# Splitting all four row blocks of a weight unit into lead and rest in a mixture-of-experts stage

## What was changed

The fourth row block of each half is split into lead and rest like the others, so no product of the 128 main rows reads the loaded weights directly (the 32 extra rows still do). Casts and subtractions cover 2048 instead of 1536 columns, and those of the tokens and activations 512 instead of 384. In a half, TensorE does the four lead-by-lead products, then four by the rest of the weights, then four by the rest of the tokens, with a wait before each group where it needs one. To make room, `a_rows` has one buffer instead of two, `y_rows2` lies in `g_sb`, and the first gating of an item therefore waits for `y_out`; `a2f` shares the buffer of `x2f`, and the id lists are shorter.

```diff
-        SPLIT, SLOTS = KH - 1, 4
-        SN = SPLIT * HALF
+        SLOTS = 4
+        SN = KH * HALF
...
-        with nc.sbuf_tensor("d_leads", [P, SLOTS, SPLIT, HALF], F32R) as leads:
+        with nc.sbuf_tensor("d_leads", [P, SLOTS, KH, HALF], F32R) as leads:
             pass
-        space = sb("space", [P, 6, D])
-        rests_own = sb("rests", [P, 2, SPLIT, HALF], F32R)
+        space = sb("space", [P, 8, D])
+        rests_own = sb("rests", [P, 2, KH, HALF], F32R)
         rest_view = rest_y.rearrange("p a b -> p (a b)")[:, 0:2 * SN].rearrange("p (s k n) -> p s k n", s=2, n=HALF)
...
-        (xl, xr), xf = (sb(n, [P, 2, SPLIT, P], F32R) for n in ("xl", "xr")), sb("xf", [P, 2, P])
-        (al, ar), af = (sb(n, [P, 2, SPLIT, P], F32R) for n in ("al", "ar")), sb("af", [P, 2, P])
-        x2f, a2f = (sb(n, [P, KC, NT2]) for n in ("x2f", "a2f"))
-        a_rows = sb("a_rows", [P, 2, HALF])
+        xl, xr = (sb(n, [P, 2, KH, P], F32R) for n in ("xl", "xr"))
+        al, ar = (sb(n, [P, 2, KH, P], F32R) for n in ("al", "ar"))
+        x2f = sb("x2f", [P, KC, NT2])
+        a2f = x2f
+        a_rows = sb("a_rows", [P, HALF])
...
-        y_rows, y_rows2 = sb("y_rows", [P, D]), sb("y_rows2", [P, QW])
+        y_rows, y_rows2 = sb("y_rows", [P, D]), g_sb[:, 0:QW]
...
@@ -1500,8 +1500,7 @@
                                              in_=y_rows2[:, :], in_offset=None, compute_op=ALU.add).then_inc(y_out, 16)
             nc.gpsimd.memset(x_rows[:, :], 0.0).then_inc(rows_clear, 1)
             nc.gpsimd.memset(x_rows2[:, :], 0.0).then_inc(rows_clear, 1)
-            nc.gpsimd.memset(y_rows2[:, :], 0.0).then_inc(rows_clear, 1)
-            pool.wait_ge(rows_clear, 3)
+            pool.wait_ge(rows_clear, 2)
...
@@ -1525,13 +1524,12 @@
                 act.wait_ge(w_in[u][t], 16 * (w + 1))
                 if u >= 4 and t == 0:
                     act.wait_ge(w_in[u][1], 16 * (w + 1))
-                nc.scalar.copy(lead[h % SLOTS], raw(u, t, slice(0, SPLIT))).then_inc(lead_done, 1)
...
             def turned_rows(w):
                 for n in range(2):
                     act.wait_ge(xt_ready, 2 * w + n + 1)
-                    nc.scalar.copy(xl[:, n], psb[2 * n + 1][:, 0:SPLIT * P].rearrange("p (k n) -> p k n", n=P))
-                    nc.scalar.copy(xf[:, n, :], psb[2 * n + 1][:, SPLIT * P:KH * P]).then_inc(xf_done, 1)
+                    nc.scalar.copy(xl[:, n], psb[2 * n + 1][:, :].rearrange("p (k n) -> p k n", n=P)).then_inc(xl_done, 1)
...
             def turned_a(w, h):
                 act.wait_ge(at_ready, 2 * w + h + 1)
-                nc.scalar.copy(al[:, h], psb[2 * h][:, 0:SPLIT * P].rearrange("p (k n) -> p k n", n=P))
-                nc.scalar.copy(af[:, h, :], psb[2 * h][:, SPLIT * P:KH * P]).then_inc(af_done, 1)
+                nc.scalar.copy(al[:, h], psb[2 * h][:, :].rearrange("p (k n) -> p k n", n=P)).then_inc(al_done, 1)
...
             def make_rest(w, u, t):
                 h = 2 * u + t
                 dve.wait_ge(lead_done, 12 * w + h + 1)
-                v.tensor_tensor(rest[h % SLOTS], raw(u, t, slice(0, SPLIT)), lead[h % SLOTS].bitcast(F32), ALU.subtract).then_inc(rest_done, 1)
+                v.tensor_tensor(rest[h % SLOTS], raw(u, t, slice(0, KH)), lead[h % SLOTS].bitcast(F32), ALU.subtract).then_inc(rest_done, 1)
...
             def rest_rows(w):
                 for n in range(2):
-                    dve.wait_ge(xf_done, 2 * w + n + 1)
-                    v.tensor_tensor(xr[:, n], psb[2 * n + 1][:, 0:SPLIT * P].rearrange("p (k n) -> p k n", n=P), xl[:, n].bitcast(F32),
+                    dve.wait_ge(xl_done, 2 * w + n + 1)
+                    v.tensor_tensor(xr[:, n], psb[2 * n + 1][:, :].rearrange("p (k n) -> p k n", n=P), xl[:, n].bitcast(F32),
                                     ALU.subtract).then_inc(xr_done, 1)
...
             def rest_a(w, h):
-                dve.wait_ge(af_done, 2 * w + h + 1)
-                v.tensor_tensor(ar[:, h], psb[2 * h][:, 0:SPLIT * P].rearrange("p (k n) -> p k n", n=P), al[:, h].bitcast(F32),
+                dve.wait_ge(al_done, 2 * w + h + 1)
+                v.tensor_tensor(ar[:, h], psb[2 * h][:, :].rearrange("p (k n) -> p k n", n=P), al[:, h].bitcast(F32),
                                 ALU.subtract).then_inc(ar_done, 1)
...
                 n = 2 * w + h
                 dve.wait_ge(gu_ready, n + 1)
                 if h == 0 and not first:
+                    dve.wait_ge(y_out, 32 * w)
                     dve.wait_ge(at2_ready, w)
                     dve.wait_ge(a2_done, w)
                     dve.wait_ge(s2_done, w)
@@ -1715,9 +1713,9 @@
                 v.scalar_tensor_tensor(g_sb, psb[2 * h][:, :], SWIGLU_LIMIT, s_sb, ALU.min, ALU.mult).then_inc(g_done, 1)
                 dve.wait_ge(gu_read, n + 1)
                 dve.wait_ge(g_done, n + 1)
-                if not first:
-                    dve.wait_ge(at_ready, n - 1)
-                v.scalar_tensor_tensor(a_rows[:, h, :], u_sb, 1.0, g_sb, ALU.add, ALU.mult).then_inc(a_done, 1)
+                if h or not first:
+                    dve.wait_ge(at_ready, n)
+                v.scalar_tensor_tensor(a_rows[:, :], u_sb, 1.0, g_sb, ALU.add, ALU.mult).then_inc(a_done, 1)
...
-            def unit(w, u, whole, l, r_, first_k, to, split_done, n, before=False):
-
-
-                for t in range(2):
-                    pe.wait_ge(w_in[u][t], 16 * (w + 1))
-                for t in range(2):
-                    last = mm(to[t], whole, raw(u, t, slice(SPLIT, KH)).rearrange("p k n -> p (k n)"), start=first_k, stop=False)
-                    if before and t == 0:
-                        last.then_inc(unit_free, 1)
-                pe.wait_ge(split_done, n)
+            def unit(w, u, l, r_, first_k, to, split_done, n, before=False):
+
+
                 for t in range(2):
                     h = 2 * u + t
+                    pe.wait_ge(lead_done, 12 * w + h + 1)
+                    for k in range(KH):
+                        last = mm(to[t], l[:, k, :], lead[h % SLOTS][:, k, :], start=first_k and k == 0, stop=False)
+                        if before and t == 0 and k == 0:
+                            last.then_inc(unit_free, 1)
                     pe.wait_ge(rest_done, 12 * w + h + 1)
-                    for k in range(SPLIT):
-                        mm(to[t], l[:, k, :], lead[h % SLOTS][:, k, :], start=False, stop=False)
-                        mm(to[t], r_[:, k, :], lead[h % SLOTS][:, k, :], start=False, stop=False)
-                        last = mm(to[t], l[:, k, :], rest[h % SLOTS][:, k, :], start=False, stop=False)
+                    for k in range(KH):
+                        mm(to[t], l[:, k, :], rest[h % SLOTS][:, k, :], start=False, stop=False)
+                    if t == 0:
+                        pe.wait_ge(split_done, n)
+                    for k in range(KH):
+                        last = mm(to[t], r_[:, k, :], lead[h % SLOTS][:, k, :], start=False, stop=False)
                     last.then_inc(half_free, 1)
...
-                pe.wait_ge(xf_done, 2 * w + 2)
-                pe.wait_ge(xr_done, 2 * w + 1)
+                pe.wait_ge(xl_done, 2 * w + 2)
                 gate_up(w, 0, first, more)
                 gate_up(w, 1, first, more)
                 if not more:
                     pe.sem_inc(gu2_ready, 1)
                 y = (psb[4][:, :], psb[5][:, :])
-                pe.wait_ge(af_done, 2 * w + 1)
+                pe.wait_ge(al_done, 2 * w + 1)
                 if not first:
                     pe.wait_ge(y_done, 2 * w)
-                unit(w, 4, af[:, 0, :], al[:, 0], ar[:, 0], True, y, ar_done, 2 * w + 1)
+                unit(w, 4, al[:, 0], ar[:, 0], True, y, ar_done, 2 * w + 1)
...
-                pe.wait_ge(af_done, 2 * w + 2)
-                unit(w, 5, af[:, 1, :], al[:, 1], ar[:, 1], False, y, ar_done, 2 * w + 2)
+                pe.wait_ge(al_done, 2 * w + 2)
+                unit(w, 5, al[:, 1], ar[:, 1], False, y, ar_done, 2 * w + 2)
```

More of the change, by code:

```diff
@@ L1343, in experts @@
         at2, at2_u = sb("at2", [P, 1]), sb("at2_u", [P, 1], U32)
-        ids_sb, e_all, e_f = sb("ids_sb", [1, P], I32), sb("e_all", [P, 1], I32), sb("e_f", [P, 1])
+        ids_sb, e_all, e_f = sb("ids_sb", [1, ITEMS + 2], I32), sb("e_all", [P, 1], I32), sb("e_f", [P, 1])
         PK = PLE // P
@@ L1348, in experts @@
         bias_raw = space[:, 2 * PK:2 * PK + 2, :]
-        pT = a_rows[:, :, 0:PLE].rearrange("p s (k n) -> p s k n", n=P)
+        pT = a_rows[:, :].rearrange("p (s k n) -> p s k n", s=2, n=P)
         ple_out = (y_rows[:, :], gsu[:, 0:2, :].rearrange("p a n -> p (a n)"))
@@ L1375, in experts @@
             sem(n) for n in ("gu_ready", "g_done", "gu_read", "s_done", "over_done", "a_done", "limits_set"))
-        at_ready, af_done, ar_done, xt_ready, xf_done, xr_done = (
-            sem(n) for n in ("at_ready", "af_done", "ar_done", "xt_ready", "xf_done", "xr_done"))
+        at_ready, al_done, ar_done, xt_ready, xl_done, xr_done = (
```

(13 more changed lines are left out.)

## The computation

```python
    xs = t[order // TOP_K]
    sizes = jnp.bincount(flat_e, length=N_EXPERTS).astype(jnp.int32)
    g = lax.ragged_dot(xs, w_gate, sizes) + b_gate[e_sorted]
    u = lax.ragged_dot(xs, w_up, sizes) + b_up[e_sorted]
    g = jnp.minimum(g, SWIGLU_LIMIT)
    u = jnp.clip(u, -SWIGLU_LIMIT, SWIGLU_LIMIT)
    a = (u + 1.0) * (g * jax.nn.sigmoid(SWIGLU_ALPHA * g))
    ys = lax.ragged_dot(a, w_down, sizes) + b_down[e_sorted]
    inv = jnp.argsort(order)
    y = ys[inv].reshape(-1, TOP_K, d)
    out = jnp.einsum('tk,tkd->td', weights.astype(y.dtype), y)
```

## Where the time went without the edit

| | before |
|---|---|
| median of 3 runs | 2855.26 us (2854.49 to 2856.16) |
| the profiled execution | 2853.3 us, span 2851.3 us |
| TensorE busy over the span | 2674.4 us, 94% |
| VectorE busy | 1923.9 us, 67% |
| ScalarE busy | 1150.3 us, 40% |
| 1750 to 2000 us: TensorE, VectorE, ScalarE busy | 250.00, 161.28, 134.77 us |
| 1750 to 2000 us: DMA share, rate | 0.89, 316 GB/s |

### One profiled run, no edit

How to read it: one execution, slowest core, us unless ns; L and a number is a source line. 1 busy time by engine, 2 the same in 40 slices (tenths; PEclk the granted TensorE clock), 3 DMA queues, 4 the chain that set the end, 5 groups by cost and what they waited for, 6 DMA issues and landing times. The chain is left out here.

```text
span 2851.3 us, 37969 instructions
## 1 busy us (share of the span) xinstructions
PE 2674.4 (94%) x12427; PEld 1735.8 (61%) x12428; DVE 1923.9 (67%) x3267; ACT 1150.3 (40%) x1501; POOL 475.9 (17%) x503
## 2 busy tenths in 40 slices
PE   6798999999999898589999999999999999999968
PEld 3565444444476467256676767666666666776756
DVE  8834699999477645456676766566666666776636
ACT  4112511111234211245565555545555555665522
POOL 0010054110000110412112212112122121221210
PEclk9859999999999899889999999999999999999989
DMA  4432000012100333669799889789798788998832
GB/s 125 71 76 94 30 30 34 25 53 70 56 1 1 128 122 116 180 245 360 250 380 321 311 295 354 270 285 365 281 345 296 278 280 287 369 358 281 309 112 93
DMA packets 271636, 565.57 MB, mean 198 GB/s; under 512 B 43202, under 2 KB 59108, under 8 KB 271556
## 3 DMA queue, kind: packets, MB, share of 16 engines
q1 hardware_dynamic: 244740, 516.75, 50.5%
q0 software_dynamic: 23760, 41.54, 6.2%
q10 hardware_dynamic: 3056, 6.24, 0.9%
HBM read 518.50 MB, written 52.12 MB: 200 GB/s over the span
## 5 line engine op out<-in xcount | busy, mean ns | idle before, releaser
L1528 ACT CAST d_leads<-ring 128x1536 fp32r<-128x1536 f32 x272 | 401.8, 1478 | 307.1 <-PE banks L1881 307.1
L1879 PE MATMUL banks<-d_leads,d_xl 128*128 128x512 f32 x816 | 375.0, 460 | 0.0
L1657 DVE TENSOR_TENSOR d_rests<-ring,d_leads 128x1536 fp32r<-128x1536 f32 x136 | 238.6, 1755 | 173.1 <-ACT d_leads L1528 173.1
L1657 DVE TENSOR_TENSOR rest_y<-ring,d_leads 128x1536 fp32r<-128x1536 f32 x136 | 238.9, 1757 | 140.4 <-ACT d_leads L1528 136.3
L1880 PE MATMUL banks<-d_leads,d_xr 128*128 128x512 f32 x816 | 318.0, 390 | 0.0
L1871 PE MATMUL banks<-ring,d_xf 128*128 128x512 f32 x544 | 263.6, 607 | 3.6 <-issue 3.6
L1528 ACT CAST d_leads<-d_w_d 128x1536 fp32r<-128x1536 f32 x136 | 201.3, 1480 | 101.5 <-PE banks L1881 101.5
L940 PE MATMUL banks<-hT,b_wring 128*128 128x512 f32 x512 | 222.3, 592 | 0.0
L1496 POOL DMA_INDIRECT s_r<-d_y_rows,d_cur x34 | 55.5, 1634 | 984.3 <-ACT d_y_rows L1555 523.8
L1880 PEld LDWEIGHTS banks<-d_leads,d_xr 128*128 128x128 f32 x816 | 153.7, 188 | 61.1 <-issue 32.5
L1879 PEld LDWEIGHTS banks<-d_leads,d_xl 128*128 128x128 f32 x816 | 153.6, 188 | 60.9 <-issue 25.3
(11 more groups left out here) (418 smaller groups left out, 4812.5 us busy)
## 6 DMA issues: line engine op xcount, KB each, us to landing
ring<-w_gate SPq DMA_DIRECT2D x136, 1024.0 KB, 8.3
ring<-w_up SPq DMA_DIRECT2D x136, 1024.0 KB, 10.6
d_w_d<-w_down SPq DMA_DIRECT2D x136, 1024.0 KB, 8.8
b_wring<-w_in SPq DMA_DIRECT2D x7, 2048.0 KB, 8.0
a_x_all<-x SPq DMA_DIRECT2D x8, 512.0 KB, 6.2
s_mix_s<-b_buf SPq DMA_DIRECT2D x16, 256.0 KB, 2.0
s_gate_a<-b_buf SPq DMA_DIRECT2D x16, 256.0 KB, 2.0
c_gate<-s_gate_a SPq DMA_DIRECT2D x16, 256.0 KB, 2.8
```

What stands on the lines that cost most here:

```text
L1528: nc.scalar.copy(lead[h % SLOTS], raw(u, t, slice(0, SPLIT))).then_inc(lead_done, 1)
L1657: v.tensor_tensor(rest[h % SLOTS], raw(u, t, slice(0, SPLIT)), lead[h % SLOTS].bitcast(F32), ALU.subtract).then_inc(rest_done, 1)
L1879: mm(to[t], l[:, k, :], lead[h % SLOTS][:, k, :], start=False, stop=False)
```

## Forecast, written ahead of the run

TensorE was taken to set the expert stage's time; of 76 us removed over 34 items, new waits leave 12 x 0.9 + 14 x 0.45 + 8 x 1.5, about 29 us, giving 2826 us, range 2790 to 2862.

## Timing with the edit

New time over old: 0.9954, so close to no change.

The changed kernel takes 2842.26 us (median of 5 runs, 2837.49 to 2844.33) where the kernel before takes 2855.26: a ratio of 0.9954, 95% interval 0.9942 to 0.9966, 13 us faster. The forecast was 2826, so 29 us. The profiled execution has a span of 2840.2 us, 11.1 less than before.

The account below looks back on a forecast made before the run.

Parts of the forecast that it names:

- The saving on TensorE: Expert stage: six split products replace the whole-precision products in each unit, removing 2.2 us per item, 76 us over 34 items.
- VectorE's longer subtractions: Subtractions of the rest on VectorE: an estimated 2.3 us for 2048 columns against 1.76 for 1536, 6.4 us more per item.
- The wait for the scatters: Before an item's first gating: second scatter lands at 14.0 us, gate and up ready at 11.5, VectorE late by 2.5.
- ordinary after ordinary: Ordinary items following an ordinary one: 0.3 to 0.5 us of the saving left in each, 14 items estimated, 14 x 0.45.
- ordinary after extra rows: Ordinary items following one with extra rows: 1.5 us left in each, scatter nearly there, 8 items, 8 x 1.5.
- with extra rows: Items with 32 extra rows: unit 5's third product group waits 1.3 us for VectorE, leaving 0.9 us, 12 x 0.9.
- The other side: Landings lengthen to 10.3 us, VectorE's chain becomes the period at 39 us, time about 2862 us; chance of slower 0.16.

## Afterwards

### Why the prediction was right in its mechanism and wrong in its size

The kernel after the change is 13 us faster (2842.26 against 2855.26), and the forecast was 29. The measured time lies in the range given (2790 to 2862). What failed is the size of what the items lose again to waits, in three of the four kinds of item. An item is one expert's batch of rows, 34 in all; 12 have 32 extra rows, the others are called ordinary. Its last unit, unit 5, is the second row half of w_down.

**The main cause of the outcome.** The change takes about 2.2 us of TensorE's work out of each item, and TensorE then loses most of it waiting for VectorE. VectorE's subtractions are longer (2.29 us where they took 1.76, twelve per item), it is made late by a new wait for the scatters of the item before, the transfers that add its results to memory (28.2 us in 21 items), and it does one subtraction of the next item's weights before the one that TensorE is waiting for, that of the activations; TensorE waits 36.0 us for it. With the subtraction of the activations moved first and the scatters' wait taken away (their source buffer no longer shared with the gating), and everything else as in the changed kernel, the time is 2790.1 us: 63.7 less than before on the same chip. Either alone gave 2813. With the weight subtractions alone back at 1536 columns (the fourth row block's rest not computed again), the time was 2796.9 us, with ScalarE's longer casts, the order and the shared buffer all as in the changed kernel.

**The saving on TensorE: right.** The forecast had 2.2 us less of TensorE's work per item. In the kernel with both waits gone an ordinary item behind an ordinary one takes 35.97 us instead of 38.25: 2.28 less; an item with extra rows, where a wait of 0.71 us for ScalarE is left, takes 47.83 instead of 49.35. The Trainium skill, in "FP8 and Floating Point Precision", TensorE Precision Notes, says that true FP32 takes four passes of the array. The trace agrees: 0.86 us for an f32 product and 0.227 for an f32r one, from start to start.

**VectorE's longer subtractions: right.** 2.3 us were estimated, 2.29 measured. The Trainium skill, in "VectorE: DVE Perf Modes", section on the TRN2 errata, gives (N + 151) / 0.96 ns for an addition of two fp32 tensors, 2291 ns at 2048 columns. The trace agrees for these subtractions (2285 to 2290 ns).

**The wait for the scatters: right in an ordinary item behind an ordinary one.** The scatters were to have landed 14.0 us after the item's first product, with the gate and up results ready at 11.5. Measured in one such item: VectorE starts its gating at 14.2, and ScalarE, which waits only for gate and up, at 11.5. Such an item was to keep 0.3 to 0.5 us; it went from 38.25 to 37.90. That their sum too came out as forecast, 6.3 us, is luck: 14 of them were counted where there are 12, one gave 1.7 us by a shorter pause at the start of the loop, the last one gave 2.3, with no next item's subtraction in front, and one lost 1.4 us to the clock.

**What failed: the terms of the other items, which carried most of the sum.**

| | forecast: items, each, sum (us) | measured: items, each, sum (us) |
|---|---|---|
| ordinary after ordinary | 14, 0.45, 6.3 | 12, 0.35, 6.3 |
| ordinary after extra rows | 8, 1.5, 12.0 | 10, 0.93, 9.1 |
| with extra rows | 12, 0.9, 10.8 | 11, 0.42, -1.9 |
| the first item (it has extra rows) | one of the 12 | -2.5 |

(Each measured item is the difference of medians; the sums are of single items, since a few differ.) The measured sums add to 11.0 of the 11.1 us by which the span is shorter; the forecast's add to 29. Of the 18 us between them, 8 are terms that were sized wrong, and the rest is the fourth item's pause (7) and the first item (3).

For an item with extra rows the forecast had 1.3 us of wait, counting only VectorE's chain, and 0.9 us left over; 0.42 was measured. TensorE waits there twice in unit 5, first for ScalarE's lead of the activations, which stands behind two casts that grew from 1.48 to 1.91 us, then for VectorE:

```profile
1411.55 1.19 PE L1870 MATMUL banks<-d_leads,d_al 128*128 128x512 f32 x4 [0.71 <-ACT d_al L1546]
1414.45 1.20 PE L1879 MATMUL banks<-d_leads,d_ar 128*128 128x512 f32 x4 [0.81 <-DVE d_ar L1664]
```

Against the 2.24 us that an ordinary item after one with extra rows gains when nothing waits (42.47 to 40.23), 1.8 are lost, 1.5 of them these two waits. The first of them was left out of the forecast, and it stays, at 8.5 us in all, in every variant.

Behind an item with extra rows an ordinary one was to keep 1.5 us, with the scatter nearly there when it is wanted; it kept 0.93. Taking the wait for the scatters away brought those items from 41.54 to 40.71, so it cost 0.8 us each, and the order of VectorE's work the other 0.5.

The first item has no item before it to hide the longer casts: TensorE waits 1.57 us for its first lead. It ends 2.5 us later than before, but 1.2 of that is the gathered tokens, which came later in this profile (at 1225.0 us against 1223.8; in the variants, with the same code up to there, at 1222.7 to 1225.1).

**A pause that no term had.** One item, the fourth, is 5.9 us longer than before. TensorE stands still 3.29 us and then works at half clock:

```profile
1366.93 1.03 PE L1923 MATMUL banks<-ident,d_x_rows 32*128 32x32 f32 x8 [3.29 <-issue]
1367.89 2.08 PE L1870 MATMUL banks<-d_leads,d_xl 128*128 128x512 f32 x4
1369.76 1.91 PE L1875 MATMUL banks<-d_rests,d_xl 128*128 128x512 f32 x4
```

"issue" says that nothing the profile shows was waited for; four products take 1.7 to 1.9 us from start to start where they took 0.91. The profile before and those of the variants have one such pause (3.64 us at 1323.54 before), at the third item; only this one has a second, where the items' loop first enters its branch for extra rows. Without it the profiled gain would have been some 6 us more, still some 12 short of the forecast. The Trainium skill, in "Runtime: NRT & Kernel Launch", Instruction fetch mechanics, says that a taken branch whose target is outside the current window forces a fetch before execution goes on. The place in the trace fits, but the other five profiles enter the same branch there without a pause, no run here isolates it, and the cause of the second pause stays open.

**The other side.** The forecast's way to a slower kernel, scatters that land so late that VectorE's chain becomes the period at 39 us, did not happen as a rule: landings had a median of 9.2 us against 8.5 before, and ordinary items behind ordinary ones stayed under 38.25, all but two (39.67 and 41.77). The DMA engines were no limit either: the kernel without the waits moved 333 GB/s at a share of 0.94 where the changed one moved 317.

### What to carry to other kernels

When work moves from the engine that sets the time to engines that have room on average, look for the operation that the first will wait for and count what stands before it in program order: here one subtraction for the next item ahead of it. A buffer shared to make room brings a wait with it, and a pace that gets faster makes that wait longer (28.2 us in all in the changed kernel, 47.3 with the shorter subtractions, which keep TensorE going). The other order and no wait for the shared buffer together gave some 51 us more (63.7 less 13), four times what the change gave; a few of them are pauses that neither edit aimed at. Price each kind of item by itself, with every engine that feeds the waiting one.

### What was not expected of the hardware

GpSimd's instructions for the scatters got longer, though their work is the same. The first took 1.62 to 1.66 us in every item before, the second 1.55 to 1.58 in all but one. In the changed kernel the second took 2.80 or 3.6 us in 18 of 34 items, and with only the order of two of VectorE's subtractions turned the first took up to 5.7. Whenever one took over 2.5 us, a subtraction of 2048 columns by VectorE overlapped it, though not every overlap lengthens it. With these subtractions at 1536 columns none took over 2.41. No run separates the two engines' work further. The forecast had no term for it.

A wait of 1.77 us can cost more than itself, too. In one ordinary item of the changed kernel TensorE waited 1.77 us, as in many others, and right behind it the granted clock fell. Windows of the changed kernel:

```profile
2532.00:2535.00 3.00, 2.42 (x12) 1.62 (x10) 3.00 (x2) 2.96 (x4) 0.00 (x0) 1.00 1.05 386
2535.00:2538.00 3.00, 1.81 (x6) 1.51 (x7) 3.00 (x3) 0.55 (x1) 0.00 (x0) 0.87 1.06 400
2538.00:2541.00 3.00, 3.00 (x9) 2.30 (x8) 3.00 (x4) 1.35 (x1) 0.00 (x0) 0.56 0.94 374
2541.00:2544.00 3.00, 3.00 (x15) 2.49 (x14) 1.18 (x4) 2.24 (x2) 0.00 (x0) 1.00 0.37 53
```

From 2538 to 2541 the clock was 0.56, near its lower level (1.2 of 2.4 GHz), and four split products took 1.7 us from start to start instead of 0.91; the item took 39.67 us where its neighbours took 37.7. Most waits of that length brought no such fall. This, and the pause above, fit the wider spread of the changed kernel's times (6.8 us against 1.7 before), but no run was made to show it.
